# Feed-forward of the even layer in one pass over all tokens, and the first projection begun on half of the columns

### What is the reference?

```python
m_lat = split(silu(c) @ w_mod + b_mod, 6)          # shift, scale, gate of mixer; shift, scale, gate of ffn
m_ctx = split(silu(c_ctx) @ w_mod + b_mod, 6)
h     = rms_norm(x, g_pre) * (1 + scale) + shift   # for x and for ctx
qkv   = h @ w_in                                   # 1024 x 1536
...                                                # attention, @ w_out, gated residual
h     = rms_norm(x, g_pre_ffn) * (1 + scale) + shift
y     = (silu(h @ w_gate) * (h @ w_up)) @ w_down   # 1024 x 2816, 1024 x 2816, 2816 x 1024
x     = x + gate * rms_norm(y, g_post_ffn)         # for x and for ctx
```

### What does the change do?

It has two parts. Feed-forward: one pass over all 512 tokens. For gate and up the weights are now the stationary side and the tokens the moving side, so `h` comes out with its columns on the partitions; all of `h` is kept (22 parts of 128 x 512), split into high and rest over the token buffers `hh` and `hl` once these are free, and all down products follow behind the last gate and up chunk. Chunk 0 is made in two steps, latent tokens and context tokens. Start: `w_mod` is loaded by 512 output columns, ordered so that shift and scale of the first 512 token columns come first; the first half of k of the first projection chunk runs between the loads of the rest. The transposes that turned a modulation row are matmuls with 8 moving columns there. Banks are renumbered to suit. Parts of the diff:

```diff
-ODD_BANKS = [(0, 1, 2, 7), (0, 1, 2, 7), (3, 4, 5, 6), (0, 1, 2, 7), (3, 4, 5, 6), (7, 4, 5, 6)]
+ODD_BANKS = [(4, 5, 6, 7), (4, 5, 6, 7), (0, 1, 2, 3), (4, 5, 6, 7), (0, 1, 2, 3), (4, 5, 6, 7)]
+Y_BANKS = (4, 6, 0, 2)
...
+HEAD_COLS = (2, 0, 3, 1)
+HEAD_BANKS = (0, 1, 7, 6)
+HEAD_MORE = len(HEAD_COLS) - 1
+HEAD_X_BANKS = ((2, 3, 4, 5), (2, 3, 7, 6))
+WIN_FIRST = 4
...
-                f_tmp = sb("f_tmp", [P, 2, D], F32, s)
-                f_mod = sb("f_mod", [P, 2, KD, P], F32, s)
-                f_silu = sb("f_silu", [P, 2, FFC], F32, s)
-                f_h = sb("f_h", [P, 2, FFC], F32, s)
-                f_hth = sb("f_hth", [P, 2, 2, 2 * P], F32R, s)
-                f_htl = sb("f_htl", [P, 2, 2, 2 * P], F32R, s)
+                f_h = sb("f_h", [P, D_FF // P, N], F32, s)
+            f_tmp = f_h[:, 0:4, :].rearrange("p (i a) n -> p i (a n)", i=2)
+            f_mod = f_h[:, 4:8, :].rearrange("p a n -> p (a n)").rearrange("p (i k n) -> p i k n", i=2, k=KD)
...
+            def fill_head(x):
+                for half in range(2):
+                    s = head_slot(x, half)
+                    dst = raw[:, s % RAW, :].rearrange("p (k n) -> p k n", n=N)
+                    src = a["e_w_mod"].rearrange("o (k p) n -> p (o k) n", p=P)[:, 4 * half:4 * half + 4,
+                                                                               HEAD_COLS[x] * N:(HEAD_COLS[x] + 1) * N]
+                    fill(s, [(dst[:, 0:2], src[:, 0:2]), (dst[:, 2:4], src[:, 2:4])])
...
+            def fill_gate_up(s, wg, wu, c):
+                for half in range(2):
+                    dst = raw[:, (s + half) % RAW, :].rearrange("p (k n) -> p k n", n=N)
+                    k0, c0 = slice(4 * half, 4 * half + 4), slice(c * FFC, (c + 1) * FFC)
+                    fill(s + half, [(dst[:, :, 0:FFC], wg[:, k0, c0]), (dst[:, :, FFC:N], wu[:, k0, c0])])
+            def fill_down(s, wd, c):
+                dst = raw[:, s % RAW, :].rearrange("p (b n) -> p b n", n=D)
+                fill(s, [(dst[:, b:b + 1], wd[:, 2 * c + b:2 * c + b + 1]) for b in range(2)])
+            fill_head(0)
+            fill_head(1)
+            fill_projection(WIN_FIRST, a["e_w_in"], 0, 0)
+            fill_head(2)
+            fill_head(3)
+            for x in range(1, 6):
+                fill_projection(win_slot(x), a["e_w_in"], x // 2, x % 2)
             fill_mods(1, MODS)
             fill_by_pair(WOUT0_S, a["e_w_out"], 2)
             eg, eu = (a[n].rearrange("o (k p) f -> p (o k) f", p=P) for n in ("e_w_gate", "e_w_up"))
             ed = a["e_w_down"].rearrange("o (b p) n -> p (o b) n", p=P)
-            for first in (FFA_S, FFB_S):
-                swiglu_stream(first, CHUNKS_E, eg, eu, ed, 0, 0, 0)
+            for c in range(CHUNKS_E):
+                fill_gate_up(FF_S + 2 * c, eg, eu, c)
+            for c in range(CHUNKS_E):
+                fill_down(FFD_S + c, ed, c)
...
+            def ff_gated(c):
+                act.wait_ge(*used(FF_S + 2 * c + 1))
+                for b in range(2):
+                    if c:
+                        act.wait_ge(ff["h"], 2 * c + b - 1)
+                    act.activation(ff_silu(b), ps[:, 4 * (c % 2) + b, :], ACT.Silu).then_inc(ff["silu"], 1)
+            def ff_hi(i):
+                act.wait_ge(ff["h"], i + 1)
+                act.wait_ge(*used(ff_part_free(i)))
+                act.activation(ff_part(hh, i), f_h[:, i, :], ACT.Copy).then_inc(ff["hi"], 1)
...
+            for t in range(LAT_TILES, TILES):
+                mixed_roots(t, t + 1)
+                norm_roots(norms[2], (t,), t - LAT_TILES, (resids[0]["x"], t))
+            norm_hi(norms[2], (2, 3), f_mod)
+            load_table(ACT.Silu)
+            split_to(FF_S + 2)
+            for c in range(CHUNKS_E):
+                split_to(FF_S + 2 * c + 3)
+                if c in (1, 2):
+                    gate(gates[c], f_gate, (c - 1,), (4 * (c % 2 == 0) + 2,))
+                if c == CHUNKS_E - 1:
+                    for i in range(4):
+                        ff_hi(i)
+                ff_gated(c)
+                split_to(FF_S + 2 * c + 4)
+            load_table(ACT.Sqrt)
+            for c in range(2, CHUNKS_E):
+                ff_hi(2 * c)
+                ff_hi(2 * c + 1)
+                split_to(FFD_S + c + 1)
+            def fed_roots(i):
+                resid_roots(resids[1], i + 1, lambda i: (mixed, TILES + i) if i < TILES - 1 else used(WIN1_S - 1),
+                            lambda i: bank_pair(Y_BANKS[i]), i)
+            for i in range(LAT_TILES):
+                fed_roots(i)
+                norm_roots(norms[3], (i,), i, (resids[1]["x"], i))
+            norm_hi(norms[3], (0, 1), f_mod)
+            fed_roots(2)
+            split_to(WIN1_S + 1)
+            norm_roots(norms[3], (2,), 2, (resids[1]["x"], 2))
+            fed_roots(3)
+            norm_roots(norms[3], (3,), 3, (resids[1]["x"], 3))
+            split_to(WIN1_S + 2)
...
+            def ff_product(c):
+                for b in range(2):
+                    dve.wait_ge(ff["silu"], 2 * c + b + 1)
+                    dve.tensor_tensor(f_h[:, 2 * c + b, :], ff_silu(b), ps[:, 4 * (c % 2) + 2 + b, :], ALU.mult).then_inc(ff["h"], 1)
+            def ff_lo(i):
+                dve.wait_ge(ff["hi"], i + 1)
+                dve.tensor_tensor(ff_part(hl, i), f_h[:, i, :], ff_part(hh, i).bitcast(F32), ALU.subtract).then_inc(ff["lo"], 1)
...
+            def head_modulate(half, i):
+                e, j = 4 * half + i, i // LAT_TILES
+                dve.wait_ge(norms[0]["xt"], e + 1)
+                if i >= 2:
+                    dve.wait_ge(norms[0]["hi"], e - 1)
+                    dve.wait_ge(norms[0]["lo"], e - 1)
+                for kk in range(4):
+                    k = 4 * half + kk
+                    ins = dve.tensor_scalar(n_mod[:, i % 2, k, :], ps[:, HEAD_X_BANKS[half][i], kk * P:(kk + 1) * P],
+                                            coef_a[:, 0, 0, k, j:j + 1], mod[:, 0, k, j:j + 1], ALU.mult, ALU.add)
+                ins.then_inc(norms[0]["t1"], 1)
+            def head_lo(half, i):
+                ks, cols = slice(4 * half, 4 * half + 4), slice(i * P, (i + 1) * P)
+                dve.wait_ge(norms[0]["hi"], 4 * half + i + 1)
+                dve.tensor_tensor(hl[:, ks, cols], n_mod[:, i % 2, ks, :], hh[:, ks, cols].bitcast(F32),
+                                  ALU.subtract).then_inc(norms[0]["lo"], 1)
...
+            scale, modulate, split = norm_parts(norms[2], (2, 3), 0, 1, f_tmp, f_mod, (4, 6))
+            for i in range(2):
+                resid(resids[0], (2 + i,), (None, (gates[0]["sb"], 2)), lambda i: bank_pair(2 * i), f_gate, f_tmp, 2 + i)
+                scale(i)
+            for i in range(2):
+                modulate(i)
+            for i in range(2):
+                split(i)
+            split_to(FF_S + 2)
+            for c in range(CHUNKS_E):
+                split_to(FF_S + 2 * c + 3)
+                if c == CHUNKS_E - 1:
+                    for i in range(4):
+                        ff_lo(i)
+                ff_product(c)
+                split_to(FF_S + 2 * c + 4)
+            for c in range(2, CHUNKS_E):
+                ff_lo(2 * c)
+                ff_lo(2 * c + 1)
+                split_to(FFD_S + c + 1)
             dve.wait_ge(st["coef1"], 4)
+            scale, modulate, split = norm_parts(norms[3], range(TILES), 1, 0, f_tmp, f_mod, Y_BANKS)
+            def fed(i):
+                resid(resids[1], (i,), ((gates[1]["sb"], 1), (gates[2]["sb"], 1)), lambda i: bank_pair(Y_BANKS[i]), f_gate, f_tmp, i)
+            fed(0)
+            scale(0)
+            fed(1)
+            modulate(0)
+            scale(1)
+            split(0)
+            modulate(1)
+            split(1)
+            fed(2)
+            split_to(WIN1_S + 1)
+            scale(2)
+            fed(3)
+            scale(3)
+            split_to(WIN1_S + 2)
...
+            def ff_chunk(c, tok=slice(0, N), before_block=None, done=True):
+                for half in range(2):
+                    s = FF_S + 2 * c + half
+                    use(s)
+                    for b in range(4):
+                        if before_block is not None:
+                            before_block(half, b)
+                        for kk in range(4):
+                            k = 4 * half + kk
+                            ins = product(ps[:, 4 * (c % 2) + b, tok], both(s, kk * N + b * P, kk * N + (b + 1) * P),
+                                          tokens(k, tok.start, tok.stop), k == 0, k == KD - 1)
+                    if done:
+                        ins.then_inc(slot_used, 1)
+            def ff_down(c, t):
+                s = FFD_S + c
+                for nh in range(2):
                     for b in range(2):
...
+                        i = 2 * c + b
+                        ins = product(ps[:, Y_BANKS[t] + nh, :],
+                                      (ff_part(hh, i)[:, t * P:(t + 1) * P], ff_part(hl, i)[:, t * P:(t + 1) * P]),
```

(215 more changed lines are left out.)

294 lines of the change are left out of this document (68 added, 226 removed).

### What does the profiler show before the change?

One profiled execution on the slowest core, in us unless ns is written; L12 is line 12 of the kernel. 1 busy time (PEld: TensorE's weight loads), 2 busy tenths in 40 slices (PEclk: granted clock), 3 DMA queues, 4 the chain that ended last, 5 costly groups with the idle time before them and its releaser, 6 DMA issues.

```text
span 1917.9 us, 25945 instructions
## 1 busy us (share of the span) xinstructions
PE 1827.0 (95%) x9352; PEld 1461.1 (76%) x9352; DVE 1345.5 (70%) x1138; ACT 1098.7 (57%) x1040; POOL 86.2 (4%) x118
## 2 busy tenths in 40 slices
PE   4999999999999999988899999999999999999997
PEld 1866577888788888756688888888888888888875
DVE  2576548545654462374688888888888888888877
ACT  3234546343533452244477777777777777777765
POOL 2010002100000000030100000000000000000100
PEclk8999999999999999999899999999999999999999
DMA  9456889955365544133599999999999999999993
GB/s 346 149 192 248 314 234 281 324 182 190 132 214 180 193 136 143 55 62 116 197 380 369 384 380 366 389 365 385 381 363 390 366 388 378 365 389 355 386 367 142
DMA packets 261829, 535.83 MB, mean 279 GB/s; under 512 B 34243, under 2 KB 79443, under 8 KB 261763
## 3 DMA queue, kind: packets, MB, share of 16 engines
q1 hardware_dynamic: 253424, 507.01, 73.9%
q0 software_dynamic: 8336, 27.95, 4.3%
HBM read 511.82 MB, written 23.07 MB: 279 GB/s over the span
## 4 chain that ended last, share of the span: by engine, by line
PE 89%; DVE 4%; ACT 2%; issue 2%; DMA 1%; SPq 0%; POOL 0%; DVEq 0%; ACTq 0%
PE ps L1438 26%; PE ps L1440 26%; PE ps L1439 26%; PE ps L1456 2%; PE ps L1643 2%; PE ps L1662 2%; DMA raw<-in_e_w_mod 1%; PE ps L1904 1%; PE ps L1617 1%; DVE wlo L939 1%; DVE neg_max L1073 1%; PE ps L1677 1%; PE ps L1483 0%; PE ps L1624 0%; PE ps L1563 0%
## 5 line engine op out<-in xcount | busy, mean ns | idle before, releaser
L939 DVE TENSOR_TENSOR wlo<-raw,whi 128x2048 fp32r<-128x2048 f32 x428 | 978.3, 2291 | 301.9 <-ACT whi L663 301.2
L663 ACT ACTIVATE whi<-raw 128x2048 fp32r<-128x2048 f32 x428 | 819.3, 1918 | 371.8 <-PE ps L1440 367.6
L1438 PE MATMUL ps<-whi,hh 128*128 128x512 f32 x1504 | 596.3, 396 | 13.6 <-DVE wlo L939 7.0
L1440 PE MATMUL ps<-wlo,hh 128*128 128x512 f32 x1504 | 588.8, 391 | 0.0
L1439 PE MATMUL ps<-whi,hl 128*128 128x512 f32 x1504 | 588.5, 391 | 0.0
L1438 PEld LDWEIGHTS ps<-whi,hh 128*128 128x128 f32 x1504 | 284.2, 189 | 73.1 <-DVE wlo L939 7.7
L1440 PEld LDWEIGHTS ps<-wlo,hh 128*128 128x128 f32 x1504 | 284.3, 189 | 60.4
L1439 PEld LDWEIGHTS ps<-whi,hl 128*128 128x128 f32 x1504 | 284.5, 189 | 56.8
L1438 PE MATMUL ps<-whi,m_hth 128*128 128x512 f32 x448 | 177.5, 396 | 1.9 <-DVE m_htl L1370 1.9
L1439 PE MATMUL ps<-whi,m_htl 128*128 128x512 f32 x448 | 177.5, 396 | 0.0
L1440 PE MATMUL ps<-wlo,m_hth 128*128 128x512 f32 x448 | 177.5, 396 | 0.0
(11 more groups left out here) (245 smaller groups left out, 1497.2 us busy)
## 6 DMA issues: line engine op xcount, KB each, us to landing
raw<-in_o_w_gate SPq DMA_DIRECT2D x224, 512.0 KB, 5.3
raw<-in_o_w_up SPq DMA_DIRECT2D x224, 512.0 KB, 5.7
raw<-in_o_w_down SPq DMA_DIRECT2D x224, 512.0 KB, 5.1
raw<-in_e_w_mod SPq DMA_DIRECT2D x48, 512.0 KB, 10.9
raw<-in_o_w_mod SPq DMA_DIRECT2D x48, 512.0 KB, 6.0
raw<-in_e_w_gate SPq DMA_DIRECT2D x44, 512.0 KB, 3.7
raw<-in_e_w_up SPq DMA_DIRECT2D x44, 512.0 KB, 4.7
raw<-in_e_w_down SPq DMA_DIRECT2D x44, 512.0 KB, 4.3
```

The lines of the kernel that those rows point to most:

```text
L663: act.activation(whi[:, n % SPLIT, :], raw[:, s % RAW, :], ACT.Copy).then_inc(hi_ready, 1)
L939: dve.tensor_tensor(wlo[:, n % SPLIT, :], raw[:, s % RAW, :], whi[:, n % SPLIT, :].bitcast(F32), ALU.subtract).then_inc(lo_ready, 1)
L1438: pe.matmul(out, lh, rh, start=start, stop=False)
L1440: return pe.matmul(out, lh, rl, start=False, stop=stop)
```

### How fast was the old version?

| what | value |
|---|---|
| median of 3 runs | 1918.73 us (1918.71 to 1921.6) |
| the profiled execution, its own time | 1919.6 us |
| its span in the profile | 1917.9 us |
| PE busy | 1827.0 us, 95% of the span |
| DVE, ACT busy | 1345.5 us (70%), 1098.7 us (57%) |
| PE in the chain that ended last | 89% of the span |
| PE busy and granted clock, 0 to 50 us | 21.33 us, 0.85 |
| PE busy and granted clock, 350 to 450 us | 100 of 100 us, 1.00 |

### What was predicted before the run?

TensorE was taken to bound the kernel in both places. Feed-forward: 17.5 us removed against 15 added, about 3 us gain; start: 8 us gain. Predicted 1908 us, range 1899 to 1915.

### What happened to the run time?

The kernel now needs 0.59% less time.

The changed kernel took 1909.18 us (median of 8 runs, 1906.58 to 1914.9), the kernel before beside it 1921.85 us (median of 8). The ratio is 0.9941, with a 95% interval of 0.9931 to 0.9952: 11.3 us faster (9.2 to 13.3).

A forecast was written before the change was run, and what follows sets the result against it.

The forecast's parts named there:

- The transposes: Feed-forward: removing 22 groups of four transposes, each costing 0.44 us on TensorE, saves 9.7 us.
- The waits and gaps of the two passes: Feed-forward: waits and issue gaps at the loops and pass ends, 6.3 + 1.5 = 7.8 us, go away.
- the splits lie off the path: Feed-forward: the halved splits, like the halved weight traffic, lie off TensorE's path; only what stands between matmuls counts.
- The new waits: Feed-forward, added: about 3.5 us before chunk 0's latent half, 6 before its context half, 4.5 at the end.
- The narrow form: Feed-forward, chunk 0: making it in two narrow steps adds about 1 us.
- The feed-forward together: Feed-forward: 17.5 us removed against 15 added, so this part gives about 3 us.
- The start: Kernel start: half the modulation there around 25 us, first product at an estimated 32 instead of 45.93; 8 us gain.
- The clock at the start: Start: first products at half rate; if early broken-up ones stayed so, no gain, part of a 1930 us case (slower 0.06).

### Why was the prediction right in sum, and wrong in both of its parts?

The time fell inside the range, 1 us from the forecast of 1908, because two errors cancelled: the feed-forward gave more than forecast and the start less. That the sum came out so near was luck.

**Main cause.** TensorE bounds the kernel in both places, and the number of 512-column matmuls hardly changed. What shortened the time is what no longer stands between them, above all the 22 groups of four transposes of h, the product of SiLU and up. A run of the kernel before with each of these groups made twice was 9.2 us slower, and its chunk cycle 0.44 us longer; so taking them away is worth 22 x 0.44 = 9.7 us. The new start adds some 3 to 5 us. With the feed-forward change alone the kernel was 5.9 us faster (1913.03 against 1919.65 us), with the start alone 2.9 us (1917.59), with both 11.3 us (1909.18 against 1921.85; all gains from the ratios).

**The transposes: right.** The forecast read 0.44 us for a group, and 9.7 us in all, from the distance between a group's start and the second matmul behind it. The page "TensorE: Matmul & The Clock Gate" of the Trainium skill, in "Part 4: PE-mode transpose", has about 275 ns for a 128 x 128 transpose in one bf16 kernel; the trace of the kernel before has nearly the same mean duration, 273 ns, for fp32. On the path one costs 0.11 us, as they overlap.

**The waits and gaps of the two passes: nearly right.** The forecast had 7.8 us; in the trace of the kernel before they sum to 8.7, as it left out 0.9 us ahead of the token rows' transposes. Two of these waits, 3.3 us, ended 0.1 us after VectorE had split a weight, which it reached late, behind the norm of the token rows. So the forecast's word that the splits lie off the path does not hold there; it holds in the dense part, where doubling them left 174.2 us of matmuls as they were.

**The down products: a term that was missing.** In the kernel before 24 of them took 5.60 us, in the changed kernel 492 took 111.52 us, 0.2267 us each instead of 0.2333. Over 528 that is 3.5 us. Neither doubled splitting by the other engines (still 0.2267) nor wider blocks in the old buffers (still 0.2333) moved it. Its cause is not known.

**The new waits: two priced too high, and what follows them forgotten.** Forecast were 3.5 us ahead of the latent part of chunk 0 (the first of gate and up), 6 us ahead of its context part, 4.5 us ahead of the odd layer's projection. Measured were 3.3, 3.2 and 2.3 us. But behind each wait the products ran at the lower clock for a while (mean granted clock 0.76, 0.72 and 0.76 in the 6 to 7 us that follow). In chunk 0 its 192 narrow products (256 columns each) took 26.5 us without their wait, where 0.12 us each, as later ones take, would be 23.0: 3.5 us. The narrow form itself costs 1.3 us (23.0 against 21.8 for the 96 wide products of a later chunk), where 1 was forecast. The same page of the Trainium skill, in "What's actually happening", says that the array runs at 1.2 GHz after it has been idle and at 2.4 GHz after sustained work; the trace of the start agrees, with 0.43 us between products of 512 columns behind a wait and 0.23 later.

**The odd layer's q part: the step that was left out.** The forecast ended the account at the first product of the odd layer's projection. The first two chunks of that projection, which make q, took 32.3 us instead of 28.6: 3.8 us of the 10.2 given back. Of these, 1.5 us fell in the first chunk, whose 96 products took 13.1 us instead of 11.7, behind the 2.3 us wait (mean clock 0.87 instead of 1.00). Another 1.2 us are a longer wait between the chunks, 3.2 us instead of 2.0, and 1.8 us slower products of the second chunk (14.1 us instead of 12.3; mean clock 0.54 from 695 to 702 us); the transposes between them took 0.7 us less. The wait is a new one: residual and norm of the context rows now follow those of the latent rows directly on VectorE and ScalarE, and VectorE came to copying the first chunk's q out of the banks that the second chunk writes only at 694.9 us. The second chunk began at 695.76, when this was done.

**The feed-forward together.** The forecast's terms give 17.5 - 15 = 2.5 us, taken as 3. In its stage 10.2 us were measured. Gone are 9.7 for the transposes, 8.7 for the old waits and 3.5 for the down products; new are 8.9 of waits, 3.5 of lower clock and 1.3 of the narrow form. That makes 8.2 of the 10.2: of the rest 0.4 is in the transposes of token rows and the spreading of the gates, and 1.6 in small differences of spacing that no run takes apart. Behind the odd layer's q part 6.4 us are left, and timed alone the part gave 5.9.

**The start: 8 us forecast, 4.9 measured in the trace, 2.9 timed alone (0.8 to 5.2).** Two steps failed. The first product was put at 32 us, with the modulation of half of the columns there around 25, and came at 35.08. TensorE multiplied the last of these modulation rows only until 28.8 us: it had made 16 transposes of token rows in 3.5 us ahead of them and turned the first rows between them. Then VectorE split the weights (2.28 us) ahead of the tokens, whose high part had been ready for 1.4 us. And the work between the products was called a delay of the last loads only; it is TensorE's own time. Rows, turns and transposes that used to fill waits now stand in the stream, so that the stretch from the first product to the last of the projection grew from 68.70 to 74.62 us. Of 10.85 us gained at its beginning 5.9 were so spent. In two of three profiled executions with the new start another 1.5 to 1.9 us went into waits for the next modulation weights, as TensorE now gets there before them.

**The clock at the start: right.** Nine products ran 0.43 us apart where thirteen did before; the granted clock from 35 to 60 us was 0.91 instead of 0.66. Cutting the stream up did not keep it low.

### What carries over to other kernels?

Where one engine is all but never idle, price a change by what stands between its long instructions, and follow the account one stage past the change: work that used to run beside a pass comes back as a serial chain at the new seam. Moving TensorE's work earlier gains only the time it spent waiting; the small work that had filled those waits does not vanish. And count a wait of TensorE of some 3 us with what follows it at half the clock, which in chunk 0 cost 3.5 us beside 6.5 us of waits.

### What did the runs show of the hardware that was not expected?

- A matmul of 512 columns in the down product cost 0.2333 us with its stationary side in the small buffers of h and 0.2267 us with it in the token buffers, at a granted clock of 1.00 in both. The experts' down products, from a small buffer of their own, cost 0.233 to 0.234 us in both kernels. Block distance did not move the slower spacing, nor the load of the other engines the faster one; place and order were not tried.
- Waits as short as 2.3 us were followed by a stretch at the lower clock (mean 0.76 over the 7 us from 677 us on); it was so in all three profiled executions that have this wait. Shorter ones went either way: behind the 2.0 us wait in the odd layer's projection the clock fell in two profiled executions (0.72 over 6 us) and stayed at 1.00 in two others, though nothing was changed at this place, and the products behind it took 12.3 to 12.4 us or 11.6.
- The kernel's own spread goes with this clock. Of 16 executions of the kernel before, the five with a mean granted clock of 0.988 or 0.989 took 1917.2 to 1918.6 us, the three at 0.983 or 0.984 1923.6 to 1924.7.
- 36 us more work for VectorE and 31 for ScalarE within 174 us of dense matmuls changed these by 0.01 us.
